# The sink of the first attention as one more column of the scores

## The edit

For each head of the first attention TensorE writes the sink into the column behind its scores, by a product of a 128x128 matrix of ones with a column that has the sink in row 0 and zeros below. The maximum and the exponential run over one column more, and the row sum includes the sink. The three separate sink operations go. A tile `sink0` is made once, and the tile of the probabilities grows from 640 to 656 columns.

```diff
+    @property
+    def wide(self):
+        return self.width + (self.sink is not None)
...
+        sink0 = sbr("sink0", [P, 8])
...
-        pr = sb("pr", [P, 2, 2, 640], F32, part)
+        pr = sb("pr", [P, 2, 2, 656], F32, part)
...
+                if J.sink is not None:
+                    for g in pair:
+                        a = J.at(g) + J.width
+                        e.matmul(ps[:, a:a + 1], cst[:, CST["ones"]:CST["ones"] + P], J.sink[:, g:g + 1], start=False, stop=True,
+                                 skip_group_check=True)
                 for g in pair if not ahead else ():
...
-                if J.sink is None:
-                    e.tensor_reduce(m, ps[:, o:o + J.width], AXX, ALU.max, negate=True).then_inc(*VS.up((J.name, "max", J.n, g)))
-                else:
-                    e.tensor_reduce(m, ps[:, o:o + J.width], AXX, ALU.max).then_inc(*VS.up((J.name, "raw max", J.n, g)))
-                    e.wait_ge(*VS[J.name, "raw max", J.n, g])
-                    e.tensor_scalar(m, m, J.sink[:, g:g + 1], -1.0, ALU.max, ALU.mult).then_inc(
-                        *VS.up((J.name, "max", J.n, g)))
+                e.tensor_reduce(m, ps[:, o:o + J.wide], AXX, ALU.max, negate=True).then_inc(*VS.up((J.name, "max", J.n, g)))
...
-                e.activation(prs[J.name][:, J.par, g, 0:J.width], ps[:, o:o + J.width], ACT.Exp, bias=m,
+                e.activation(prs[J.name][:, J.par, g, 0:J.wide], ps[:, o:o + J.wide], ACT.Exp, bias=m,
                              accum_out=sm[:, J.par, 4 + g:5 + g]).then_inc(*EX.up((J.name, J.n, g)))
-                if J.sink is not None:
-                    e.activation(sm[:, J.par, 8 + g:9 + g], m, ACT.Exp, bias=J.sink[:, g:g + 1]).then_inc(
-                        *EX.up((J.name, "sink", J.n, g)))
...
-            rs, es = sm[:, J.par, 4:4 + nh], sm[:, J.par, 8:8 + nh]
-            if J.sink is not None:
-                e.wait_ge(*EX[J.name, "sink", J.n, nh - 1])
-                e.tensor_tensor(rs, rs, es, ALU.add).then_inc(*VS.up((J.name, "sum", J.n)))
-                e.wait_ge(*VS[J.name, "sum", J.n])
-            else:
-                e.wait_ge(*EX[J.name, J.n, nh - 1])
+            rs = sm[:, J.par, 4:4 + nh]
+            e.wait_ge(*EX[J.name, J.n, nh - 1])
...
+                    e.wait_ge(*VF["sink row"])
                     pe_scores(e, first_[0])
...
+            e.tensor_scalar(sink0[:, :], v_("sink", 0, 8), ident[:, 0:1], None, ALU.mult).then_inc(*VF.up("sink row"))
...
-                J.sink, J.k0, J.i, J.c = v_("sink", 4 * j + 2 * h2, 2), k, i, 4 + 2 * j + h2
+                J.sink, J.k0, J.i, J.c = sink0[:, 4 * j + 2 * h2:4 * j + 2 * h2 + 2], k, i, 4 + 2 * j + h2
```

## The program it belongs to

```python
s_ctx = jnp.einsum('bqkgd,bckd->bkgqc', q_i, k_ctx).astype(jnp.float32) * scale
logits = jnp.concatenate([s_win, s_ctx, sink_logits(sink, s_win.shape[:-1])], axis=-1)
p = jax.nn.softmax(logits, axis=-1)
p_win = p[..., :3 * BLOCK].astype(v.dtype)
p_ctx = p[..., 3 * BLOCK:3 * BLOCK + L].astype(v.dtype)
```

## Where the time went without the edit

| what | value |
|---|---|
| time, median of 3 runs | 2185.06 us (2184.48 to 2186.07) |
| span of the profiled execution | 2184.8 us |
| TensorE products, busy | 2137.6 us (98%) |
| VectorE, busy | 1051.2 us (48%) |
| ScalarE, busy | 760.9 us (35%) |
| GpSimd, busy | 162.2 us (7%) |
| first attention: first scores, last put of its outputs | 133.8 us, 226.7 us |

### Profiler output for the unedited kernel

One profiled execution on the slowest core, in us unless ns is written; L12 is line 12 of the kernel. 1 busy time (PEld: TensorE's weight loads), 2 busy tenths in 40 slices (PEclk: granted clock), 3 DMA queues, 4 the chain that ended last, 5 costly groups with the idle time before them and its releaser, 6 DMA issues.

```text
span 2184.8 us, 26520 instructions
## 1 busy us (share of the span) xinstructions
PE 2137.6 (98%) x11332; PEld 1753.3 (80%) x11332; DVE 1051.2 (48%) x1398; ACT 760.9 (35%) x1152; POOL 162.2 (7%) x138
## 2 busy tenths in 40 slices
PE   6989999999999999999999999999999999999999
PEld 4878778888888888888888888887876677888887
DVE  5758675555446333333543334374474356434322
ACT  5336432222235222223222222333456545222211
POOL 0073000000001000000111100020000002111000
PEclk9999999999999999999999999999999999999999
DMA  9422446556432333233333323334100112333232
GB/s 357 167 85 75 139 158 208 173 195 202 145 103 65 97 97 97 92 102 96 97 97 97 97 87 106 107 95 125 55 1 1 39 58 77 97 97 97 92 106 72
DMA packets 192150, 237.74 MB, mean 109 GB/s; under 512 B 4833, under 2 KB 176129, under 8 KB 191905
## 3 DMA queue, kind: packets, MB, share of 16 engines
q1 hardware_dynamic: 189696, 230.43, 32.5%
q0 software_dynamic: 2336, 5.62, 0.8%
HBM read 231.31 MB, written 2.10 MB: 107 GB/s over the span
## 4 chain that ended last, share of the span: by engine, by line
PE 87%; DVE 6%; ACT 4%; DMA 1%; issue 1%; SPq 0%; DVEq 0%; ACTq 0%
PE ps L477 25%; PE ps L479 25%; PE ps L478 25%; PE ps L769 3%; PE ps L699 2%; PE ps L804 1%; ACT pr L728 1%; DVE wl L386 1%; PE ps L502 1%; ACT wh L348 1%; PE ps L573 1%; DVE tmp L612 1%; DVE xl L624 1%; DMA raw<-in_mix_out_w 1%; PE ps L2388 1%
## 5 line engine op out<-in xcount | busy, mean ns | idle before, releaser
L477 PE MATMUL ps<-xh,wh 128*128 128x512 f32 x1672 | 654.6, 391 | 4.9 <-DVE wl L386 1.4
L478 PE MATMUL ps<-xl,wh 128*128 128x512 f32 x1672 | 651.0, 389 | 0.0
L479 PE MATMUL ps<-xh,wl 128*128 128x512 f32 x1672 | 651.0, 389 | 0.0
L386 DVE TENSOR_TENSOR wl<-raw,wh 128x2048 fp32r<-128x2048 f32 (+2 forms) x168 | 374.4, 2229 | 468.7 <-ACT wh L348 468.7
L348 ACT CAST wh<-raw 128x2048 fp32r<-128x2048 f32 (+1 forms) x169 | 312.7, 1850 | 339.1 <-PE ps L479 261.7
L477 PEld LDWEIGHTS ps<-xh,wh 128*128 128x128 f32 x1672 | 313.2, 187 | 76.9 <-issue 5.9
L479 PEld LDWEIGHTS ps<-xh,wl 128*128 128x128 f32 x1672 | 313.2, 187 | 66.5
L478 PEld LDWEIGHTS ps<-xl,wh 128*128 128x128 f32 x1672 | 313.3, 187 | 64.4
L478 PE MATMUL ps<-hl,wh 128*128 128x512 f32 x736 | 287.3, 390 | 0.0
L477 PE MATMUL ps<-hh,wh 128*128 128x512 f32 x704 | 274.2, 389 | 0.0
L479 PE MATMUL ps<-hh,wl 128*128 128x512 f32 x704 | 274.0, 389 | 0.0
(11 more groups left out here) (383 smaller groups left out, 2005.9 us busy)
## 6 DMA issues: line engine op xcount, KB each, us to landing
raw<-in_ffn_w SPq DMA_DIRECT2D x52, 1024.0 KB, 5.4
raw<-in_ada_w SPq DMA_DIRECT2D x40, 1024.0 KB, 5.3
raw<-in_ffn_wg SPq DMA_DIRECT2D x22, 1024.0 KB, 5.4
raw<-in_ffn_wu SPq DMA_DIRECT2D x22, 1024.0 KB, 5.4
raw<-in_ffn_w SPq DMA_DIRECT2D x16, 896.0 KB, 4.7
raw<-in_ffn_wd SPq DMA_DIRECT2D x16, 896.0 KB, 4.7
raw<-in_w_in SPq DMA_DIRECT2D x10, 1024.0 KB, 5.3
raw<-in_ffn_wd SPq DMA_DIRECT2D x8, 1024.0 KB, 5.1
```

The costliest lines, as they stand in the source:

```text
L386: e.tensor_tensor(wl[s][:, 0:n], r[:, 0:n], wh[s][:, 0:n].bitcast(F32), ALU.subtract).then_inc(*WLO.up(i))
L477: e.matmul(dst, ah, bh, start=start, stop=False)
L478: e.matmul(dst, ah, bl, start=False, stop=False)
L479: return e.matmul(dst, al, bh, start=False, stop=stop)
```

## Expected

The prediction took TensorE to bound the stage's middle jobs, VectorE and ScalarE the first and last; 3.6 us regained against 1.6 us of products made about 2 us faster: 2183.2 us, between 2179.8 and 2186.5 us.

## Measured

Change in run time: +0.20%.

| | before | after |
|---|---|---|
| median, us (8 runs each) | 2185.57 (2183.29 to 2187.71) | 2190.83 (2189.47 to 2192.64) |
| span of the profiled execution, us | 2184.8 | 2189.2 |
| scores of job 1, start, us | 140.66 | 140.69 |
| first products of the next weights, start, us | 216.63 | 220.31 |
| from the one to the other, us | 75.97 | 79.62 |

The kernel became slower: ratio 1.0020, with an interval of 1.0011 to 1.0028, which is 2.4 to 6.1 us. The prediction had 2183.2 us, and its range ended at 2186.5 us. Of the 4.4 us between the two profiled spans, 3.65 us come about between the scores of job 1 and the first products of the next weights. TensorE's granted clock from 140 to 148 us, where job 1 runs, is 0.58 in the mean in both profiled executions, so a different clock is not the cause of these 3.65 us.

The account below looks back on a forecast made before the run.

Parts of the forecast that it names:

- The middle of the stage is bounded by TensorE: Middle jobs of the first attention's sixteen: the chain of waits runs through TensorE alone, 5.16 us from scores to scores.
- Two products cost at most 0.23 us a job: Added one-column products on TensorE: priced from 128-column rows 0.115 us apart, 0.23 us a job as upper estimate.
- Some eight jobs pay for them: TensorE-bound jobs of the stage: the saving is off the path and the products cost about 8 x 0.2 = 1.6 us.
- Some six jobs give back 0.6 us each, 3.6 us: First jobs and last four, bound through VectorE and ScalarE: removed sink operations return about 0.6 us each, 3.6 us.
- The net of the stage is carried to the end: Stage end leads straight into the next weights, so its net carries: about 2 us faster, less than 0.2%.
- The way in which it would end slower: Products can't hide weight loads, 0.4 us each: eight TensorE-bound jobs lose 6.4 us, about 2190 us; slower by over 0.2%: 0.07.

## Review

### Why the prediction was wrong

The main cause: the 32 one-column float32 products cost TensorE 0.45 us in each of 16 jobs, in a stage that TensorE bounds or nearly bounds from end to end, while the operations that they replace were worth at most about 1.5 us there. With the products alone taken out of the changed kernel it took 2185.52 us, level with before (ratio 0.9991, 0.9980 to 1.0002), and in one trace of each, from the scores of job 8 to those of job 15, the time fell from 37.17 to 34.01 us, 0.45 us a job. With the products issued twice, the same stretch grew by another 3.12 us, again 0.45 us a job. With the products in bfloat16 they cost 0.05 us a job, and the kernel was level with before again (ratio 0.9992, 0.9981 to 1.0003).

- *The middle of the stage is bounded by TensorE.* Right: a middle job went from 5.16 to 5.61 us, all on TensorE.
- *Two products cost at most 0.23 us a job.* Wrong, and the first of the two mis-sized terms: they cost 0.45 us. The estimate took twenty rows in 2.29 us for twenty products. They are ten products of two passes: a job turns five blocks for two heads, which is ten products in the source. The spacing of 0.115 us is that of a pass, and two products are four passes, 0.45 us. That a product has one column instead of 128 saves next to nothing, since 0.45 / 4 = 0.11 us a pass is the same spacing. The Trainium skill, page "TensorE: Matmul & The Clock Gate", section "LDWEIGHTS (loading the stationary operand)", puts a weight load at its columns divided by 1.2, in nanoseconds; for 128 columns that makes 107 ns, an estimate from that page. The trace agrees in the spacing, 0.11 us a pass, but not in the rows of the single loads, which are 198 ns in the mean. The same page of the Trainium skill, section "Weight-path perf modes — Fast Weight Load (FWL) and DoubleRow", says that the faster load is for weights that aren't float32; the trace agrees: with the products in bfloat16 their mean load is 97 ns.
- *Some eight jobs pay for them.* Wrong. With the products in, the chain of waits runs through TensorE in every job from 1 to 15, the first and the last jobs too. Those had only a small margin: without products jobs 13 and 14 took 4.37 and 4.17 us on TensorE alone, where the kernel before took 4.61 and 4.89 us through the softmax. Against these margins of 0.24 and 0.72 us stand 0.45 us of products a job.
- *Some six jobs give back 0.6 us each, 3.6 us.* Wrong, the second mis-sized term. The durations of the removed operations were read as path because the chain ran through VectorE and ScalarE. With nothing put in their place, their removal shortened the stage by 1.2 us (75.97 to 74.76 us): 0.9 us between job 8 and job 15, and 0.25 us between job 1 and job 8. About 1.0 us of the 1.2 us is TensorE's granted clock in job 1, 0.79 in the one trace and 0.58 in the other, which took its scores, masks and turn from 5.95 to 4.91 us. In the first jobs something else ended last: VectorE's diagonal waited for GpSimd. With GpSimd's operations cut to 8 of 1024 columns, the kernel before took 34.20 us from job 1 to job 8 instead of 36.84 us, and the kernel without products and separate operations 33.72 us instead of 36.59 us; of the first of these falls, 1.1 us are the clock in job 1. Between the two kernels with GpSimd cut, at the same clock in job 1, that leaves 0.48 us, and 1.47 us over the whole stage.
- *The net of the stage is carried to the end.* Right as far as it can be followed: the stage grew by 3.65 us, the next transfer of weights is waited for from 235.86 us on instead of 232.20 us, and the profiled spans differ by 4.4 us. The medians differ by 5.3 us, and 3.65 us lie within the interval of 2.4 to 6.1 us. Paired product by product, the two traces stay 3.83 us apart from 280 to 660 us. The distance then changes in three steps, each where the granted clock differs between the two: to 4.7 us by 690 us (clock 0.89 from 660 to 690 us in the kernel after, 0.94 in the kernel before), to 6.3 us by 1440 us (0.91 from 1420 to 1440 us, against 1.00), and back to 4.4 us by 1800 us (1.00 from 1780 to 1800 us, against 0.83). The change is to the first attention alone, so these later steps are put down to the clock of the two executions; no run tests that.
- *The way in which it would end slower.* It named about 2190 us, by a one-column product that can't hide its weight load, at 0.4 us each in eight jobs. The time and the kind of cause were right, the time in part by luck: the price was 0.22 us a product instead of 0.4 us, in sixteen jobs instead of eight, and it is the price of a product with 128 columns too. It had no share in the sum.

The terms do not simply add. Products and removal change where VectorE's diagonal falls in time, and with it how long it waits for GpSimd: 16 diagonals took 8.7 us in the kernel after, 14.1 us with its products out, and 6.8 us with GpSimd quiet. So the products of the 15 jobs from job 1 on, 15 x 0.45 = 6.75 us, cost the changed kernel only 4.9 us in the stage, since part of what was won without them went into these waits; and of the 4.9 us some 1.1 us are the clock in job 1 (scores to turn in 6.49 us with the products and 4.91 us without, less 0.45 us). Without products and with a quiet GpSimd the stage took 71.89 us, with its chain of waits on TensorE alone. The kernel before had about 4 us more than that, waits and some 1.1 us of clock, and the products fill the waits and go beyond them. Added to the kernel before, with its separate operations kept, they cost 9.6 us, and that kernel took 2194.06 us against 2186.35 us.

### What to carry to other kernels

Before a row of a matrix product is used as a price, its count is held against the products in the source: a float32 product stands in this profile as two rows, and a pass with 128 columns of weights cost 0.11 us whether it moved 128 columns or one. Moving small operations from VectorE and ScalarE to TensorE was a loss here, because TensorE had too little room in that stage; its room is read from the time of a job on TensorE alone, not from whether the chain runs elsewhere. Where a chain runs through an operation whose duration differs from job to job (0.42 to 2.36 us here), that wait is to be explained before the fixed operations beside it are counted as a saving. Before a stretch of one trace is compared with that of another, the granted clock of both is read: here it was worth 1.1 us in one job, as much as the whole saving in question.

### What the runs showed of the hardware that was not expected

- A one-column float32 product costs as much of TensorE's time as one of 128 columns: 0.45 us for two, against 0.46 us for two of the turn (ten in 2.29 us). In bfloat16, behind the same gap and with the weights that the masks use next, two cost 0.05 us.
- VectorE's float32 product of two tiles in SBUF (128x256, 0.42 us) waited for a GpSimd addition that began before it: begun 0.26 us into one of 2.35 us, it took 2.36 us and ended 0.27 us after it. The Trainium skill, page "SBUF — State Buffer", section "Who interferes with whom", says that such an instruction contends with a GpSimd instruction that reads SBUF; section "SBUF: two separate sides" says that the first to start holds the shared ports for its whole length. The trace agrees for the addition. For GpSimd's product with a per-partition scalar the trace does not agree with the whole length: the diagonal of the kernel before that began at 156.44 us, 0.27 us into such an operation of 2.84 us, took 1.11 us and ended 1.5 us before it. In the kernels before and after, seven diagonals began 0.07 to 0.91 us into such an operation, and all seven ended 1.38 to 1.40 us after its start; the nine that began 1.36 us or more after its start took their usual 0.42 to 0.43 us.
- TensorE's granted clock was 0.50, the lower level (1.2 GHz), from 141 to 144 us, after 0.56 us of work in the four before; the four passes of job 1 took 0.94 us there, and 0.54 us in the later jobs. How long it stayed there differed between executions: the mean from 140 to 148 us was 0.50 to 0.79 in the eight traces.
